# Dot products that read the token rows from PSUM instead of SBUF

## What was changed

ScalarE copies the 1024 columns of the tile's token rows into the two PSUM banks that hold TensorE's expert sum in the v stage, once the tile before has had its sum read. VectorE waits for the copy, and its dot products read these banks as their second input. TensorE zeroes the banks only when all 128 dot products of the tile are done.

```diff
+        h_banks = ps[:, BANKS:BANKS + 2, :].rearrange("p b n -> p (b n)")
+        h_copied = count("h_in_banks")
...
             s_v = gather_rounds(tables[1], t, u_free, ROUNDS * (k + 1) - 1, v_free, ROUNDS * k, routed[l, t])
+            if k:
+                banks_read = sum_read.now()
+
+            @block.scalar
+            def _(act):
+                if k:
+                    act.wait_ge(*banks_read)
+                act.wait_ge(*routed[l, t])
+                for b in range(2):
+                    nc.scalar.copy(ps[:, BANKS + b], h[:, t, b * 512:(b + 1) * 512]).then_inc(*h_copied.up())
+            h_ready = h_copied.now()
+
+            @block.vector
+            def _(dve):
+                dve.wait_ge(*h_ready)
...
             def dot(dve, j, arrival, kept):
                 dve.wait_ge(slot_in[j], arrival)
-                nc.vector.tensor_tensor_reduce(ring[:, j, :], ring[:, j, :], h[:, t, :], 1.0, 0.0, ALU.mult, ALU.add,
+                nc.vector.tensor_tensor_reduce(ring[:, j, :], ring[:, j, :], h_banks, 1.0, 0.0, ALU.mult, ALU.add,
                                                kept).then_inc(u_used, 1)
...
             @block.tensor
             def _(pe):
-                if k:
-                    pe.wait_ge(*sum_read.now())
+                pe.wait_ge(u_used, HK * (k + 1))
                 for b in range(2):
                     nc.tensor.matmul(ps[:, BANKS + b], zero_w, zeros, start=True, stop=False)
```

## The computation

```python
def peer(h, w_q, sub_keys, u_tab, v_tab):
    ...
    def chunk(args):
        xc, ic, gc = args
        a = jax.nn.gelu(jnp.einsum('td,thkd->thk', xc, jnp.take(u_tab, ic, axis=0), preferred_element_type=F32))
        return jnp.einsum('thk,thkd->td', (gc * a).astype(v_tab.dtype), jnp.take(v_tab, ic, axis=0))
    ...
```

## Where the time went without the edit

| | |
|---|---|
| time, median of 3 | 6025.14 us |
| the profiled execution, its own time | 6041.13 us |
| span of the profile | 6039.3 us |
| TensorE busy | 2782.9 us (46%) |
| VectorE busy | 3503.2 us (58%) |
| ScalarE busy | 654.0 us (11%) |
| GpSimd busy | 3220.2 us (53%) |
| moved by DMA | 1543.63 MB, mean 256 GB/s |
| of it by GpSimd's gathers | 1342.34 MB |

### Profiler output for the unedited kernel

How to read it: one execution, slowest core, us unless ns; L and a number is a source line. 1 busy time by engine, 2 the same in 40 slices (tenths; PEclk the granted TensorE clock), 3 DMA queues, 4 the chain that set the end, 5 groups by cost and what they waited for, 6 DMA issues and landing times.

```text
span 6039.3 us, 37643 instructions
## 1 busy us (share of the span) xinstructions
PE 2782.9 (46%) x7984; PEld 1265.2 (21%) x7999; DVE 3503.2 (58%) x6785; ACT 654.0 (11%) x1638; POOL 3220.2 (53%) x2884
## 2 busy tenths in 40 slices
PE   7746668016147227227453788205305426306226
PEld 1433434002013112113212443102102113102002
DVE  6042431897873674664626651697893566874664
ACT  1111311001011001001000221001001101001001
POOL 0000000577776577775325640377775777777776
PEclk9768569559569659668776898658758868759669
DMA  5231011689889899989567872389888999889999
GB/s 207 77 75 49 1 42 63 222 286 332 306 308 347 254 327 345 337 317 351 216 229 264 304 256 77 116 287 321 306 303 296 328 372 358 299 302 346 343 322 332
DMA packets 462308, 1543.63 MB, mean 256 GB/s; under 512 B 48604, under 2 KB 62044, under 8 KB 457772
## 3 DMA queue, kind: packets, MB, share of 16 engines
q0 software_dynamic: 368640, 1342.34, 62.7%
q1 hardware_dynamic: 93512, 199.50, 9.6%
HBM read 1529.38 MB, written 12.29 MB: 255 GB/s over the span
## 4 chain that ended last, share of the span: by engine, by line
PE 25%; DMA 23%; DVE 19%; POOL 15%; issue 15%; ACT 1%; POOLq 1%; SPq 1%; DVEq 0%; ACTq 0%
POOL arena L1765 14%; DMA arena<-in_peer_v_dram,arena 10%; DVE arena L1807 8%; DMA arena<-in_peer_u_dram,arena 5%; PE ps L1611 4%; PE ps L1884 4%; PE ps L1885 3%; PE ps L662 3%; DMA arena<-in_ada_w_dram 2%; PE ps L772 2%; PE ps L314 2%; PE ps L811 1%; DMA arena<-in_odd_w_in_dram 1%; PE ps L1185 1%; POOL arena L1758 1%
## 5 line engine op out<-in xcount | busy, mean ns | idle before, releaser
L1765 POOL DMA_INDIRECT arena<-in_peer_u_dram,arena x1280 | 1669.6, 1304 | 733.4 <-issue 338.2
L1807 DVE CUSTOM_DVE_ANT_0 arena<-arena 128x1024 f32<-128x1024 f32 x1280 | 1532.3, 1224 | 449.1 <-DMA arena<-in_peer_u_dram,arena 369.8
L1765 POOL DMA_INDIRECT arena<-in_peer_v_dram,arena x1280 | 1375.2, 1074 | 621.7 <-issue 297.1
L1884 PE MATMUL ps<-arena 128*128 128x512 f32 x1280 | 745.7, 666 | 1601.0 <-ACT arena L1877 1135.6
L1896 DVE SCALAR_TENSOR_TENSOR arena<-arena 128x1024 f32<-128x1024 f32 x640 | 822.3, 1285 | 867.7 <-DMA arena<-in_peer_v_dram,arena 832.3
L1758 POOL COPY arena<-arena 128x8 uint32 (+1 forms) x320 | 175.4, 548 | 1450.2 <-DVE arena L1731 1448.9
L1885 PE MATMUL ps<-arena 128*128 128x512 f32 x1280 | 687.9, 620 | 0.0
L1884 PEld LDWEIGHTS ps<-arena 128*128 128x128 f32 x1280 | 208.2, 198 | 2034.1 <-DMA arena<-in_peer_v_dram,arena 741.5
L1877 ACT ACTIVATE arena<-arena 128x128 f32<-128x128 f32 x640 | 252.8, 401 | 1300.0 <-PE ps L1885 1298.9
L1885 PEld LDWEIGHTS ps<-arena 128*128 128x128 f32 x1280 | 255.3, 199 | 330.4 <-issue 330.4
L1611 PE MATMUL ps<-arena 128*128 128x512 f32 (+1 forms) x1024 | 292.0, 446 | 62.7 <-DMA arena<-in_peer_w_q_dram 62.7
(11 more groups left out here) (231 smaller groups left out, 2602.1 us busy)
## 6 DMA issues: line engine op xcount, KB each, us to landing
arena<-in_ada_w_dram SPq DMA_DIRECT2D x24, 2048.0 KB, 9.6
arena<-in_peer_w_q_dram SPq DMA_DIRECT2D x16, 2048.0 KB, 15.6
arena<-in_peer_u_dram,arena POOLq DMA_INDIRECT x1280, 6.1
arena<-in_peer_v_dram,arena POOLq DMA_INDIRECT x1280, 6.2
arena<-in_even_w_in_dram SPq DMA_DIRECT2D x8, 2048.0 KB, 17.2
arena<-mod_rows SPq DMA_DIRECT2D x8, 1536.0 KB, 7.6
arena<-in_odd_w_in_dram SPq DMA_DIRECT2D x6, 2048.0 KB, 14.3
arena<-s_in SPq DMA_DIRECT2D x4, 2048.0 KB, 12.6
```

The lines of the kernel that those rows point to most:

```text
L1765: nc.gpsimd.indirect_dma_start(out=ring[:, j, :], out_offset=None, in_=table, in_offset=bass.IndirectOffsetOnAxis(ap=islot[:, parity, j:j ...
L1807: nc.vector.tensor_tensor_reduce(ring[:, j, :], ring[:, j, :], h[:, t, :], 1.0, 0.0, ALU.mult, ALU.add, kept).then_inc(u_used, 1)
L1884: nc.tensor.matmul(ps[:, BANKS], diag[:, q % DIAGS], ring[:, j, 0:512], start=False, stop=False)
```

## Measured

Change in run time: -3.2%.

The changed kernel takes 5831.49 us (median of 4, 5829.84 to 5836.06) against 6025.01 us (6019.14 to 6026.42): a ratio of 0.9682, 95% interval 0.9665 to 0.9699. The profiled execution spans 5828.0 us, 211.3 us less than that of before; the medians differ by 193.5 us, because the profiled execution of before took 6041.13 us, 16 us over its median.

The account below looks back on a forecast made before the run. VectorE's 369.8 us of idle time for u rows was taken to bound the gain, 60% of it returning: 6025 - 220 + 35 for PSUM reads = 5840 us, range 5745 to 5935 us.

Parts of the forecast that it names:

- The lock: u gather issues: a dot with two SBUF inputs locks GpSimd out until done; with one, issues near 0.93 us.
- 48 us of GpSimd a tile: u stages: 128 issues a tile, each shortened from 1304 to 930 ns; not all of it on the path.
- The bound: u stages: VectorE's idle time before u rows, 369.8 us over all tiles, limits the return; 60% taken, about 220 us.
- the first u stage: First u stage: VectorE busy 200.9 of 220 us, so only about 19 us can come back.
- the prompt tile of layer 0: Prompt tile's u stage: runs beside a mixer that sets the time itself, a reason to take only 60%.
- The last u stages: Last u stage, at 327 GB/s: some 6%, about 13 us, to more than 25 us if only GpSimd sets the pace.
- The price of PSUM: Dots reading PSUM: 0.05 us more each where VectorE is the limit, some 700 dots, 35 us.
- the return: All u stages: about 220 us comes back, 60% of VectorE's 369.8 us idle for u rows.
- The other two prices: Each tile: two ScalarE copies hide behind VectorE's last two sum passes, TensorE's later bank zeroing behind the gelu.

## Afterwards

### Why the prediction was right, and where it was off

**The main cause.** In the kernel before, a dot product read both inputs from SBUF, and a gather's issue on GpSimd that began during one waited for it: 1304 ns in the mean, and 1.97 us in the median where it began in a dot's first 0.25 us. With one input in PSUM the issue takes 968 ns. GpSimd could then keep VectorE supplied, and the ten u stages (the stretches in which VectorE takes a tile's dot products) shrank from 2445.6 to 2229.2 us in the profiled executions, with the v stages unchanged (2028.1 and 2029.9). With the copies and waits of the change kept, but the dots reading SBUF again, the ratio to the kernel before was 1.0014 (0.9992 to 1.0036). With the dots in PSUM, and GpSimd slowed by an added copy to about the pitch of before (a median of 1.51 us from one u issue to the next, against 1.49), the ratio was 0.9964 against the change's 0.9682. So GpSimd's pace carries nine tenths of the gain, 2.82 of 3.18 points; what the other tenth is was not tested. The same lock shows on GpSimd's index copies, which fell from 548 to 392 ns, 50 us in all beside the issues' 430 us.

**The lock.** The prediction read it from issues of 1.99 us beside dots and 0.93 us beside a search with one SBUF input, and expected 0.93 in the changed kernel. That held: 0.94 us beside dots in the timeline, 968 ns in the mean. The Trainium skill's page "SBUF — State Buffer", section "Who interferes with whom", says: "A DVE instruction with at most one SBUF input, outside the 2-port perf modes, does not contend with GpSimd" (DVE is VectorE), and that one with two SBUF inputs contends with a GpSimd instruction that reads SBUF. The issue of a gather has `arena`, where its indices stand, among its inputs in the profile; so by that rule the lengthening beside dots goes with the operand, and the traces agree: 1.99 us with two inputs, 0.94 us with one. The prediction's wording, that the issue ends once the dot is done, was too simple. With the dots back in SBUF an issue that began 0.05 us after a dot's start took 1.99 us and so ended 0.89 us into the next dot; apart from 3 of the 851 issues that began during a dot in the kernel before, it is held up at its beginning only.

**How much of it was on the path.** The prediction allowed 48 us of GpSimd a tile, but took only 60% of VectorE's 369.8 us of idle time before u rows, 220 us in all. In the profiled executions that idle time fell by 227.0 us and the u stages by some 216 us. Between the medians the gain was 193.5 us, the profiled execution of before having been 16 us over its median. The bound, that a stage can give no more than VectorE's idle time in it, worked where it was used: the first u stage was to give at most 19 us and gave 17.0, with VectorE now busy for 206 of its 215 us; the prompt tile of layer 0, beside a mixer, gave nothing (394.3 and 398.5 us).

**The last u stages were under-sized.** For the last one the prediction took the v stage's 348 GB/s as the likely ceiling, some 6% or 13 us, and more than 25 us only if GpSimd alone set the pace. It gave 29.4 us and the one before it 41.1 us: the last ran at 393 GB/s. The 348 GB/s of the v stage was not the limit of DMA, and the trace of the kernel before had a stretch that says so, at 372 GB/s (window, then busy of PE, PEld, DVE, ACT, POOL, clock, DMA share, GB/s):

```profile
4831.00:4982.00 151.00, 39.43 (x165) 27.50 (x166) 105.37 (x177) 7.85 (x15) 117.03 (x93) 0.62 0.99 372
```

**The price of PSUM did not exist.** The prediction added 35 us, 0.05 us for each of 700 back-to-back dots, having seen no dot with a PSUM input; the row it went by, two additions of 512 columns with a PSUM input at 686 ns each, is 1372 ns against the dot's 1224, and no price of a dot. Measured, a dot takes 1218 ns in place of 1224, and follows the last after 1.14 to 1.15 us in both kernels. This is the term of the sum that failed. Without it the sum would have said 5805 us; the return was over-sized by some 26 us, 220 for a median gain of 193.5 us, and made up for most of the 35 us, so it is luck that 5840 us lies as near to the measured 5831.49 us as it does. The other two prices, ScalarE's copies and TensorE's later zeroing of the banks, were put at nothing, and with the dots back in SBUF and these kept the ratio to the kernel before was 1.0014 (0.9992 to 1.0036), which can't be told from nothing.

### What to carry to other kernels

Where GpSimd issues gathers and VectorE works on what they bring, compare the issue's duration beside VectorE's instructions with two SBUF inputs and beside others: 1.99 against 0.94 us is a lock, and moving a reused operand to PSUM takes it away for two short copies a tile. Before counting on it, look up how much VectorE idles in each stage, as that idle time, not the time taken off GpSimd, bounds what comes back: here 430 us of issue gave 194 us. The pace of another stage is not by itself a ceiling: the v stage moved 348 GB/s at a DMA share of 0.95, and the last u stage then ran at 393 GB/s with a share of 1.01. And look at every VectorE instruction that stands beside the gathers: here the v stage's additions, with two SBUF inputs, kept their lock, and the v issues their length (1074 and 1065 ns).

### What the runs showed of the hardware that was not expected

- A dot product of 1024 f32 columns costs VectorE the same with its second input in PSUM as in SBUF (1218 and 1224 ns), although that input spans two banks.
- An issue of an indirect DMA is held up by the VectorE instruction that runs when it begins. Beside a steady row of dots of two SBUF inputs, 1.15 us apart, it takes about 1.10 + 0.89 us if it begins with a dot, 1.40 us if it begins half way, and 0.96 us at the dot's end; it doesn't wait for the next dot, but for 3 of 851 issues in the kernel before (8.03, 4.87 and 4.87 us).
- Part of the 0.30 us between two issues on GpSimd can be used for other work: a copy of 0.25 us placed there added 0.13 us to the pitch, and one of 0.37 us added 0.26 us.
- The gathers of 4 KB rows reached 393 GB/s in the last u stage, at a DMA share of 1.01.
